# Which load of a weight block is followed by its rounded store, in a layer kernel on eight cores

**Trace summary.** One profiled execution on the slowest core, in us unless ns is written; L12 is line 12 of the kernel. 1 busy time (PEld: TensorE's weight loads), 2 busy tenths in 40 slices (PEclk: granted clock), 3 DMA queues, 4 the chain that ended last, 5 costly groups with the idle time before them and its releaser, 6 DMA issues.

```text
span 1139.2 us, 20857 instructions; the slowest of 8 cores (1121.7 to 1139.2 us)
## 1 busy us (share of the span) xinstructions
PE 1021.1 (90%) x6764; PEld 527.6 (46%) x6876; DVE 585.1 (51%) x926; ACT 676.1 (59%) x1515; POOL 91.8 (8%) x150
## 2 busy tenths in 40 slices
PE   3899777996779899999899789989899999999996
PEld 1455543443445555445446444444455444444442
DVE  4453777834746363353536666157446754372004
ACT  4664666753678756664457846546458963565334
POOL 1102000110000000001101001100000000000000
PEclk9998977998889999999999899999899999999999
DMA  9999996798794548379999968977773324358431
GB/s 208 228 198 123 181 193 125 140 184 173 158 183 114 109 106 196 99 194 240 238 234 201 265 168 219 207 240 253 260 251 127 112 89 190 111 174 307 148 112 74
DMA packets 64680, 203.16 MB, mean 178 GB/s; under 512 B 10370, under 2 KB 13232, under 8 KB 53408
## 3 DMA queue, kind: packets, MB, share of 16 engines
q0 software_dynamic: 44352, 145.94, 56.3%
q1 hardware_dynamic: 20224, 55.90, 15.8%
HBM read 206.87 MB, written 49.48 MB: 225 GB/s over the span
## 4 chain that ended last, share of the span: by engine, by line
PE 56%; DMA 13%; ACT 11%; issue 9%; DVE 8%; SPq 1%; ACTq 0%; DVEq 0%; POOL 0%; POOLq 0%
PE p_PB L899 14%; PE p_PB L1155 11%; PE p_PA L905 10%; PE p_PA L899 10%; DMA s_ring<-wts 4%; DMA s_xs<-y 3%; PE p_PA L1055 2%; DMA s_ring<-copies 2%; PE p_PA L1155 2%; DVE p_PA L1797 2%; ACT s_P L1323 2%; DMA mvo<-s_tCB 2%; PE p_PA L1018 2%; DMA copies<-s_ring 2%; ACT s_tCB L1461 1%
## 5 line engine op out<-in xcount | busy, mean ns | idle before, releaser
L899 PE MATMUL p_PB<-s_hnB,s_ring 128*128 128x512 bf16 x988 | 230.8, 385 | 6.7 <-DVE s_acc L1834 3.0
L1155 PE MATMUL p_PB<-s_ring,s_hid 128*128 128x512 bf16 x871 | 204.0, 382 | 5.5 <-ACT s_hid L1463 1.7
L899 PEld LDWEIGHTS p_PB<-s_hnB,s_ring 128*128 128x128 bf16 x1024 | 99.9, 99 | 121.0 <-issue 11.8
L1461 ACT ACTIVATE s_tCB<-p_PB 128x512 f32<-128x512 f32 (+1 forms) x160 | 82.2, 513 | 98.0 <-PE p_PB L899 94.8
L1155 PEld LDWEIGHTS p_PB<-s_ring,s_hid 128*128 128x128 bf16 x896 | 86.5, 99 | 101.4 <-issue 9.0
L899 PE MATMUL p_PA<-s_UV,s_ring 128*128 128x512 bf16 x532 | 124.2, 388 | 3.8 <-DVE s_UV L1548 1.5
L1834 DVE TENSOR_TENSOR s_acc<-s_acc,p_PB 128x512 f32<-128x512 f32 x84 | 56.8, 685 | 132.1 <-PE p_PB L1155 132.0
L905 PE MATMUL p_PA<-s_ring,s_mixT 128*128 128x512 bf16 x497 | 115.4, 386 | 7.5 <-DMA s_ring<-copies 3.4
L1463 ACT ACTIVATE s_hid<-s_tCB 128x512 bf16<-128x512 f32 x128 | 80.6, 630 | 12.6 <-ACT s_tCB L1461 1.1
L899 PEld LDWEIGHTS p_PA<-s_UV,s_ring 128*128 128x128 bf16 x544 | 53.3, 100 | 68.7 <-issue 10.7
L905 PEld LDWEIGHTS p_PA<-s_ring,s_mixT 128*128 128x128 bf16 x512 | 50.0, 99 | 67.8 <-issue 13.7
(11 more groups left out here) (245 smaller groups left out, 1417.7 us busy)
## 6 DMA issues: line engine op xcount, KB each, us to landing
s_ring<-copies POOLq DMA_DIRECT2D x60, 1024.0 KB, 6.8
s_ring<-wts POOLq DMA_DIRECT2D x50, 1024.0 KB, 19.5
copies<-s_ring POOLq DMA_DIRECT2D x27, 1024.0 KB, 19.7
s_xt<-xh SPq DMA_DIRECT2D x16, 512.0 KB, 9.5
y<-s_acc SPq DMA_DIRECT2D x14, 512.0 KB, 6.6
s_xs<-xh SPq DMA_DIRECT2D x12, 512.0 KB, 9.7
s_gbc<-gpost SPq DMA_DIRECT2D x12, 512.0 KB, 11.9
y<-s_xt SPq DMA_DIRECT2D x12, 512.0 KB, 3.8
```

What stands on the lines that cost most here:

```text
L899: m = mm(out[:, 0:n], lhsT=w[:, kc, oc * 128:(oc + 1) * 128], rhs=src[:, kc, c0:c0 + n], start=(kc == 0), stop=(kc == 7))
L1155: m = mm(out[0:r, :], lhsT=hidden(g)[:, (8 * c + kc) % 12, ti * 128:ti * 128 + r], rhs=w[:, kc, :], start=(kc == 0 and (c == 0 or not whol ...
L1461: activation(out=tCB[:, 0:n], in_=PB.of["up", g, c, j][:, 0:n], func=AF.Relu).then_inc(*up("relu", g, c, j))
```

**Starting point.**

| | before |
|---|---|
| time, median of 3 runs | 1141.51 us (1139.95 to 1257.53) |
| profiled execution | 1140.34 us, span of its slowest core 1139.2 us |
| spans of the cores | 1121.7 to 1139.2 us |
| PE busy | 1021.1 us, 90% |
| ACT, DVE, POOL busy | 676.1, 585.1, 91.8 us |
| block loads from float32, from copies, stores | 50, 60, 27 |
| HBM read, written | 206.87 MB, 49.48 MB |
| mean granted TensorE clock of the slowest core | 0.955 |

**Task.**

```python
q, k, v, u = in_proj(rms_norm(xp, g_mix_pre[l]), w_in[l])          # w_in: 1024 x 2560 = blocks q, k, v, ga, gb
a = band_attn_prompt(q, k, v, att_rel_bias[l])                     # 8 heads x 64, nine chunks of 64
u_ext = jnp.pad(u, ((0, 0), (CONV_WIDTH - 1, 0), (0, 0)))
c = conv_branch(u_ext, w_dw[l], b_dw[l], conv_ln_g[l], conv_ln_b[l])
xp = xp + rms_norm(merge_out(a, c, g_attn_out[l], g_conv_out[l], w_out[l]), g_mix_post[l])   # blocks wout0, wout1
...
mk, mv = mem_kv(mem_prompt, g_mem_kv[l], w_mem_k[l], w_mem_v[l])   # used once: wk0, wk1, wv0, wv1
xp = xp + rms_norm(mem_attn(rms_norm(xp, g_mem_pre[l]), mk, mv, w_mem_q[l], w_mem_o[l]), g_mem_post[l])  # wq0, wq1, wo0, wo1
xp = xp + rms_norm(sq_relu_mlp(rms_norm(xp, g_ffn_pre[l]), w_ffn_up[l], w_ffn_down[l]), g_ffn_post[l])   # up0..up7, dn00..dn31
```

**Modification.** Blocks of the feed-forward (`up`, `dn`) are stored at their first load (group 0) and come from the copies from group 1 on. Blocks `wout`, `wq` and `wo` are stored at their second load (group 1) and come from the copies from group 2 on; `q`, `k` and `v` stay at the second load, `ga` and `gb` at the first. The stores of `ga` and `gb` are issued behind the loads of the sample caches instead of between the first five block loads. All four lists of turns are new.

```diff
 def keep_at(w):
 
-    return EARLY if w in ("q", "k", "v") or w[:2] in ("dn", "up") else 0
+    return 0 if w in ("ga", "gb") or w[:2] in ("up", "dn") else EARLY
...
                     if kept(g, w):
                         pending.append(entry)
-                    for held in [x for x in pending if BLOCKS.index(x) + 2 <= BLOCKS.index(entry)]:
+                    for held in [x for x in pending if max(NSLOT - 1, BLOCKS.index(x)) + 2 <= BLOCKS.index(entry)]:
                         keep(held)
...
             pool.wait_ge(*at("d_x", 0, 0))
             weights(BLOCKS[:NSLOT])
             caches_to_transpose()
+            for entry in list(pending):
+                keep(entry)
             weights(BLOCKS[NSLOT:NSLOT + 2])
             caches()
             weights(BLOCKS[NSLOT + 2:])
...
 TURNS = {
-    "PE": [(4, 8), (0, 23), (4, 3), (0, 2), (4, 2), (0, 2), (4, 3), (0, 1), (3, 8), (4, 2), (0, 2), (4, 3), (0, 2),
+    "PE": [(4, 8), (0, 23), (4, 3), (0, 2), (4, 2), (0, 2), (4, 3), (0, 1), (4, 2), (3, 8), (4, 3), (0, 3), (4, 2),
...
```

More of the change, by code:

```diff
@@ L372 @@
 TURNS = {
[35 rows of a table removed]
-    "ACT": [(4, 9), (0, 21), (4, 1), (0, 1), (4, 2), (0, 1), (4, 5), (0, 1), (3, 4), (4, 3), (0, 5), (4, 4), (0, 8),
[30 rows of a table removed]
-    "DVE": [(0, 7), (4, 11), (0, 18), (4, 2), (0, 2), (4, 4), (0, 1), (3, 8), (4, 3), (0, 1), (4, 2), (0, 2), (4, 2),
[29 rows of a table removed]
[35 rows of a table added]
+    "ACT": [(4, 9), (0, 21), (4, 1), (0, 1), (4, 2), (0, 1), (4, 5), (0, 1), (3, 4), (4, 7), (0, 12), (5, 3), (0, 1),
[29 rows of a table added]
+    "DVE": [(0, 7), (4, 11), (0, 18), (4, 2), (0, 2), (4, 4), (0, 1), (4, 1), (3, 6), (4, 1), (3, 1), (4, 1), (3, 1),
[30 rows of a table added]
 }
```

**After the run.** The edit hardly moved the run time (+0.37%).

The kernel with the change takes 1143.76 us (median of 14 runs, 1141.79 to 1199.44), the one before 1140.6 us (median of 14 runs, 1135.78 to 1257.53). The ratio is 1.0037, with a 95% interval from 1.0019 to 1.0054: 0.4% slower, about 4 us by the ratio, and clear of noise. In a part of the runs of several kernels here the cores of one die had a lower granted clock, and the ratios leave such runs out.

A forecast was written before the change was run, and what follows sets the result against it. The prediction took TensorE to set the time, with DMA engines full behind it. Its terms, 3.4 + 3 + 1 + 1 - 2, gave about 6 us of gain, so 1135 us, range 1123 to 1148 us.

The forecast's parts named there:

- a sum of about 6 us: Whole span: 3.4 for a weight wait, 3 of idle time, 1 of clock, 1 for gate stores, less 2 for moved stores.
- the moved stores cost 1 or 2 us: From 350 to 540 us: 16 stores moved to group 0's feed-forward cost 1 or 2 us where loads wait for stores.
- TensorE sets the time, and the DMA engines can be full behind it: TensorE nearly full at 400 to 450 and 700 to 750 us; in the latter, DMA share 1.03 still feeds it.
- Ten float32 loads fewer, nearly all behind TensorE: Ten float32 block loads become rounded ones, 19.5 against 6.8 us to land: 127 us saved, nearly all behind busy TensorE.
- 3.4 + 3 + 1 us: Gains: 3.4 us TensorE wait on a weight load, 3 of its idle time from 550 to 650, 1 from steadier clock.
- The strongest way to the other side: First feed-forward: stores heading GpSimd's queue delay loads, TensorE loses some 10 us, clock falls; about 1152 us, no separate chance.
- The gate stores: First 45 us: two gate blocks' stores behind the caches free about 2 MB of traffic; gain 1 us at most.

**Why the prediction was wrong.**

The forecast was 1135 us, a small gain, from a sum of about 6 us. The kernel became 0.4% slower: 1143.76 us against 1140.6. That is inside the stated range of 1123 to 1148 us, but on the other side of no change.

**The main cause.** In group 0's feed-forward the changed kernel stores 16 blocks, and in the same stretch it also reads group 1's wout, wq and wo again from float32 and stores those six. Together they keep the DMA engines full. From 400 to 500 us on one core there are 18 block transfers instead of 13, they take 85.9% of the engines' time instead of 54.2%, and float32 loads land in 27.7 us instead of 12.2. In a ring of five slots a block then lands when TensorE already stands there, and the stretch from group 1's first memory query projection to its first feed-forward step, the stretch in question below, takes 145.9 us instead of 126.7. With the six blocks stored at their first load again, that stretch takes 129.0 us and the kernel 1123.2 us (ratio 0.9895 to the kernel before); with the feed-forward stores back at the second load instead, 129.3 us and 1127.64 us (0.9928). With the new order of steps and the old stores it takes 129.2 us and the kernel 1129.1 us (0.9951). So neither part costs anything in this stretch alone, and both together turn a gain of 0.5 to 1% into a loss of 0.4%. With only the six further stores put back and the float32 reads kept, 12.6 of the 16.9 us between 145.9 and 129.0 went away.

What separates the kernels is not the number of transfers or the bytes: with the six blocks stored at their first load there were still 17 transfers, and 20.50 MB moved against 20.74, but they took 66.1% of the engines' time. That the full engines, and not the order of the transfers within the queue, make the landings long is argued from these shares; no run separates the two.

**The step that failed: the moved stores cost 1 or 2 us.** The forecast set 2 us against the gain, for 16 moved stores in a stretch with a DMA share of 0.64. The stretch in question lost 19.2 us, against 2.5 (129.2 - 126.7) with the new order alone, so the new stores and reads cost some 17 there. For the 16 feed-forward stores by themselves the term was large enough: with them alone the stretch took 129.0 us. What the forecast put at nothing is the other half of the change. It counted ten float32 loads fewer, which is 16 fewer in group 1's feed-forward and six more in group 0's, and it let only the 16 stores move, while the six blocks' stores move too. Those six blocks, which group 1 had read as copies that landed in 4.5 to 6.7 us, come in group 0's feed-forward as float32 loads with a store each. Over the span of 350 to 540 us that the forecast named, the DMA share of one core (core 3) rose from 0.68 to 0.98.

On that core the waits for DMA in the stretch are 8.1 + 4.0 + 0.9 = 13.0 us. The rest of the loss goes with the granted clock. From 450 to 500 us its mean was 0.90 where it had been 1.00. From 476 to 486 us, behind the 8.1 us of waiting, it was 0.50, the lower of the two levels (1.2 of 2.4 GHz), and the 32 matmuls that came there took 9.9 us, where the same 32 took 7.1 before.

The 4.0 us among the waits are for copies that SyncE issues, of the convolution's input from one SBUF tile to another; with the new order and the old stores that wait is 0.4 us. The Trainium skill (Trainium Kernel Development and Optimization, Key Constraints) says that DMAs issued from SyncE, ScalarE and GpSimd run on the same 16 DMA engines and interleave. The trace fits that: the sixteen small copies, on another queue than the blocks, took 9.3 us to land (median) where they took 6.0 with the old stores. But the DMA share while they were on the way was near full in both (1.10 and 1.07), so it is not shown which block transfers held them back.

**TensorE sets the time, and the DMA engines can be full behind it.** Right for the kernel before, but carried over wrongly. From 700 to 750 us the share was 1.03 and TensorE was busy 49.61 us, and the forecast took that as a sign that a full DMA share does no harm. It says only that the loads there were issued early enough. The quantity that decides is the time between a block's landing and its first use: on core 3 it was over 20 us for five blocks in a row from 455 to 488 us before, and 0.2 us for two of them after.

**Ten float32 loads fewer, nearly all behind TensorE.** Right in traffic: HBM reads fell by 10.48 MB. The stretch from group 1's first feed-forward step to group 2's fell from 236.9 to 226.7 us, where the forecast had 3.4 + 3 + 1 us to gain. A part of the 10.2 us is the new order: with it and the old stores the stretch takes 232.4, so the order gives 4.5 and the stores and reads 5.7. With the old order they gave 2.6 (236.9 to 234.3).

**The strongest way to the other side**, stores and waits at the head of GpSimd's queue in the first feed-forward, each load late and the clock lower behind the gaps, at about 1152 us, was named as the rival, and its outcome is what happened: from 400 to 500 us the queue stood 43.6 us for loads to land and 22.9 us for stores. But these waits made the two loads that came latest only 4.8 and 3.7 us later in their issue, and the transfers themselves took 26.4 and 25.7 us longer. With the old order of steps the new stores and reads make the kernel 1.5% slower (ratio 1.015). With the new order's own gain (0.9951) that would leave 1.0%, and 0.4% was measured. By stretches, they cost 20.1 us in the stretch in question with the old order and 16.7 with the new one, and they give back 2.6 and 5.7 us in the next. Why they fit the new order better is not shown, and the small size of the measured loss is in that part luck.

**The new order of steps.** It was left out of the sum. Alone it gave a ratio of 0.9951, about 5.5 us: the kernel reaches group 0's first feed-forward step 7.0 us earlier (299.8 against 306.8), and group 1's feed-forward stretch is 4.5 us shorter, less 6.4 and 2.5 us in the two stretches between.

**The gate stores.** The forecast was a gain of 1 us at most for issuing them later. No run settles it: with them issued early again the stretch up to group 0's first feed-forward step was 0.8 us shorter on four cores (297.5 against 298.3), which is within the spread of the cores.

**What to carry to other kernels.**

Before a store or a reload is moved, list the transfers of every kind that will share the new stretch, those that other clauses of the same change send there too, and compare the time each load will take then with its spare time before its first use in the ring. In these runs a full DMA share was harmless as long as that spare time was positive, and nothing showed in TensorE's waits until it was used up; then the loss grew fast. With 6.3 or 5.6 us as the least spare time the stretch took 129.0 and 129.3 us, with three blocks late by 2.6 us in all it took 133.3, and with 13.0 us of such waits, after the change, 145.9. Stores of cached weights are best spread so that no stretch has both the loads that can't be avoided and two families of stores. Of the kernels tried here the fastest, at 1123.2 us, stores the output projection's and memory attention's blocks at the first pass and the feed-forward's at the first pass too, but not the former at the second.

**What was not expected of the hardware.**

The two parts did not add. Each alone left the stretch from group 1's first memory query projection to its first feed-forward step at 129.0 and 129.3 us, the 129.2 of neither, and together they made it 145.9. Taking six stores out of the full stretch gave back 12.6 us, and turning six float32 reads into copies after that gave 4.3. The quickest landings of a block on core 3 in any of these kernels were 4.4 us for a copy load, 7.3 us for a float32 load and 7.5 us for a store: a store of a rounded block took about as long as a float32 load, which reads twice its bytes (HBM reads fell by 10.48 MB for ten of them), and 3.1 us longer than the load of the same rounded bytes.
